# Transposes of the last token tile: SyncE's transposing DMA in the place of TensorE and ScalarE

## The chip, the cores and the metric

The kernel runs on 8 cores of one Trainium2 chip, two dies of four cores. Each core takes one sequence of the prompt batch (2048 tokens) and 16 of the 128 sample tokens, and computes on its own; nothing is exchanged. The time is device microseconds of the slowest core, the median of several runs.

## The reference, cut to what matters

One decoder layer in inference, width 1024. For each prompt token the reference computes

```
z   = rmsnorm(x, norm1_g) @ w_in            # 1792 columns: RG-LRU branch, its gate, q, k, v
rec = rglru(conv(xr)) * gelu(gr)            # a scan over the tokens
s   = q @ k.T / 8, masked to the token itself and the 128 before it, one sink logit per head
p   = softmax([s, sink])[..., :-1];  att = p @ v        # 8 query heads, 2 kv heads
h   = x + concat(rmsnorm(rec), rmsnorm(att)) @ w_out
ff  = silu(hn @ w_gate) * (hn @ w_up),  hn = rmsnorm(h, norm2_g)    # 2816 wide
y   = rmsnorm(h + ff @ w_down, final_norm_g)
```

The sample tokens go through the same layer with a cache of 128 keys and values. The outputs are y, the last 128 keys and values, and the states of the convolution and of the recurrence. Two operands have to be turned for the matmuls: the probabilities p (queries in rows, wanted with keys in rows for p @ v), and the normalised tokens hn (tokens in rows, wanted with features in rows for w_gate and w_up).

## The kernel before

**Tiles and steps.** The prompt goes through in four tiles u = 0 to 3 of 512 tokens. A step t has 68 slots; slot j of it is unit j of tile t's feed-forward layer (`ffn`): twice (h = 0, 1) 22 units of gate and up (8 matmuls of 512 columns each, L581), then 12 units of the down projection (L610). Beside the feed-forward layer of tile t, step t carries the mixing part of tile t + 1: input projection (`kv`, `q`, `rg`), recurrence, attention (`att`), `tail`, `wout`, and the norms. So the last tile, u = 3, is mixed in step t = 2, and step t = 3 is its feed-forward layer with little beside it. In the profiled execution step 2 runs from 514.1 us to 691.1 us.

**What sets the order.** `timetable(t)` lists, slot by slot, which stage of which task is emitted. `STARTS` gives the slot in which a task begins; stage k of a task is emitted k slots later. Every engine walks the same list and emits its own instructions of each stage, so each engine is a queue in program order, and semaphores tie the engines to one another. For tile 3, attention blocks m = 0 to 7 (128 queries by 4 heads by 256 keys each) begin in slots 10, 17, 20, 27, 32, 37, 42, 46.

**A block of attention** (`att`, stages): 0 scores on PE (L514), 1 mask and row minimum on DVE (L1022), 2 exponentials on ACT into P (L815), 3 eight 128x128 transposes on PE into a PSUM bank (L520), 4 a copy of that bank to PTS on ACT (L828), 5 p @ v on PE (L528), 6 division by the denominator on DVE (L1041 to L1050). P and PTS have two buffers each, used in turn by m; the exponentials of block m wait until block m - 2 has been read out of its P.

**Norm 2 of 128 tokens** (`norm` of kind n2, stages): 0 squares on ACT, 1 the root on POOL, 2 the scaled tokens on DVE into one of two XN buffers (L943), 3 eight transposes on PE (L433), 4 a copy to XT2 on ACT (L748). For tile 3 the four groups s = 0 to 3 begin in slots 53, 55, 57 and 62 of step 2. Unit 0 of step 3 needs all four. XT2 is free once gate and up of the tile before are done, which is slot 55.

**SyncE's queue (SP).** SP issues nearly all DMAs of this stretch: the bf16 weights of the feed-forward layer come from a scratch in DRAM into nine slots WF, one load (L1330) of 256 KB per unit, each issued once the unit that used the slot nine units earlier is done. A load is therefore issued eight units before its use. Rows of tile 3, the sample outputs and the cache copies go through the same queue. PSUM has eight banks: FB0 to FB3 for the feed-forward layer, MB0 to MB3 for the rest, given out in the order in which they come free.

Of the kernel before, what the change touches and what calls it, by code (L numbers as in the profile page):

```python
# [17 lines left out]
NF = 22  # L18
# [120 lines left out]
XSTG_SLOT = 10  # L139
STAGE_AT = {}  # L140


def timetable(t):
# [4 lines left out]
    u, plan = t + 1, []  # L148

    def task(start, stages, name, *args):  # L150
        plan.append((start, STAGE_AT.get((t, name), range(stages)), name, args))

# [69 lines left out]
def emit(nc, T, places):  # L222
# [113 lines left out]
    XNSLOT = norm_slots()  # L336

    def by_head(bank):
        return bank[:, 0:128].rearrange("p (c g b) -> p c g b", c=4, g=2)
# [75 lines left out]
    def pe_program(e):  # L415
# [9 lines left out]
        def norm(k, kind, u, s):  # L425
            if k == 3 and kind not in ("f", "fs"):
                R = norm_of(kind, u, s)[1]
                pe.wait_ge(*after("xn", kind, u, s))
                pe.wait_ge(*after("idb"))
                ps = bf(take(("nt", kind, u, s), "xt", kind, u, s))  # L430
                x = XN[XNSLOT[(kind, u, s)]]
                for c in range(8):
                    ins = e.transpose(ps[:, c * 128:c * 128 + R], x[0:R, c * 128:(c + 1) * 128], IDB[0:R, 0:R])  # L433
                ins.then_inc(*done("norm_t", kind, u, s))
# [9 lines left out]
        def kv(k, u):  # L444
            if k == 0:
                pe.wait_ge(*after("xt", "n1", u, 3))
                chunk(K_, ("k", u), "kt", u)
# [18 lines left out]
        def rg(k, u, a):  # L466
            b = a + 1
            if k == 0:
                pe.wait_ge(*after("xt", "n1", u, 3))
                chunk(XR_[a], ("xr", u, a), "xr", u, a)  # L470
# [28 lines left out]
        def att(k, u, m):  # L499
            i, cp = m // 2, m % 2  # L500
            if k == 0:
# [13 lines left out]
                ins.then_inc(*done("score", u, m))  # L515
            if k == 3:
                pe.wait_ge(*after("exp", u, m, 3))
# [4 lines left out]
            if k == 5:  # L522
                pe.wait_ge(*after("pts_a" if u else "pts", u, m))
                pe.wait_ge(*after("vtok", u))
# [39 lines left out]
        def ffn(j, t):  # L564
            h, jj = divmod(j, 34)
            if jj < 22:
                fl, gu = divmod(jj, 2)
                f = HF * h + fl
                if not jj and not h:
                    pe.wait_ge(*after("xt", "n2", t, 3))  # L570
                pe.wait_ge(*after(*unit_landed(t * UNITS + j)))
# [148 lines left out]
    def act_program(e):  # L720
# [3 lines left out]
        def norm(k, kind, u, s):  # L724
            src, R, so, ro, g = norm_of(kind, u, s)
            if k == 0:
# [13 lines left out]
                e.activation(JUNK[0:R, :], src, AF.Square, accum_out=SM[0:R, so:so + 1]).then_inc(*done("sq", kind, u, s))  # L740
            if k == 4 and kind not in ("f", "fs"):
                act.wait_ge(*after("norm_t", kind, u, s))
# [63 lines left out]
        def att(k, u, m):  # L806
            o = 44 + 4 * (m % 2)
            if k == 2:
                act.wait_ge(*after("nm", u, m))
                if m >= 2:  # L810
                    act.wait_ge(*after("p_t", u, m - 2))
                elif u:
                    act.wait_ge(*after("p_t", u - 1, m + 6))
                for hc in range(4):
                    e.activation(P[m % 2][:, hc * 256:(hc + 1) * 256], MB.of(("sc", u, m, hc // 2))[:, (hc % 2) * 256:(hc % 2 + 1) * 256], AF.Exp,  # L815
                                 bias=SM[:, o + hc:o + hc + 1], scale=-1.0 if u else 1.0).then_inc(*done("exp", u, m, hc))
            if k == 3:
# [3 lines left out]
                e.activation(SM[:, o + 8:o + 12], SM[:, o + 24:o + 28], AF.Exp).then_inc(*done("sinkexp", u, m))  # L821
            if k == 4 and u:
                act.wait_ge(*after("p_t", u, m))
# [97 lines left out]
    def dve_program(e):  # L921
# [3 lines left out]
        def norm(k, kind, u, s):  # L925
# [11 lines left out]
            if n:  # L937
                dve.wait_ge(*after("norm_t", *before[n - 1]))
            if g is None:
# [377 lines left out]
    def sp_program(e):  # L1317
# [57 lines left out]

        def norm(k, kind, u, s):
            if k == 4 and kind == "f":
                sp.wait_ge(*after("y", "f", u, s))
# [23 lines left out]
        def kv(k, u):  # L1402
            if k == 4 and u == NT - 1:
                sp.wait_ge(*after("kvo", 0))
                e.dma_start(out=pk_d, in_=KVOUT[:, 0, :]).then_inc(*landed("o_kv", 0))
                e.dma_start(out=pv_d, in_=KVOUT[:, 1, :]).then_inc(*landed("o_kv", 1))

        def wout(k, u, s):
            if k == 1 and u == NT - 1 and s == 3:
# [17 lines left out]
        for n in range(4):  # L1427
            load_w(n)
        walk(e, {"winc": winc, "woutc": woutc, "lead": lead, "copies": copies, "smp": smp, "norm": norm, "xres": xres, "xstg": xstg, "kv": kv, "wout": wout, "ffn": ffn})
        for s in range(4):  # L1430
# [125 lines left out]
```

## Time and profile before

| | us |
|---|---|
| median of 3 runs | 823.15 |
| lowest, highest of them | 820.73, 872.99 |
| span of the profiled execution, slowest core | 818.1 |
| spans of its eight cores | 813.7 to 818.1 |
| PE busy in the span | 731.5 (89%) |
| DVE, ACT, POOL busy | 456.2, 369.1, 194.5 |

The span runs from the first to the last instruction of a core; a run's time has a few microseconds more around it (the lowest run is 2.6 us above this span, the median 5.05 us). PE is TensorE's matmuls, PEld its weight loads, DVE VectorE, ACT ScalarE, POOL GpSimd, SPq SyncE's queue. Ends of matmuls are modelled and overlap the next start, so a cost on PE is read from start to start.

### The profile page before, as it was taken

The page shows a single profiled execution, that of the slowest core. Times are in us where ns is not written, and L with a number is a line of the kernel's source. Part 1 is how long each engine was busy: PE and PEld are TensorE (multiplying, and loading weights), DVE is VectorE, ACT ScalarE, POOL GpSimd, SP SyncE. Part 2 cuts the span into 40 slices and gives each one's busy share as a digit, 9 for nine tenths or more (in the row PEclk, how much of TensorE's full clock was granted, in tenths as well). Part 3 has the DMA queues.
Part 4 walks back from the last instruction along what each step waited for, and adds up shares of the span by engine and source line. Part 5 has one row for each costly group of instructions (what it writes and reads, how often), then busy time and mean ns, then how long its engine had stood idle before and what let it go on. Part 6 is the DMA issues. An engine that isn't in the chain of part 4 may idle for free.

```text
span 818.1 us, 14968 instructions; the slowest of 8 cores (813.7 to 818.1 us)
## 1 busy us (share of the span) xinstructions
PE 731.5 (89%) x4661; PEld 367.0 (45%) x4746; DVE 456.2 (56%) x915; ACT 369.1 (45%) x666; POOL 194.5 (24%) x376
## 2 busy tenths in 40 slices
PE   1966399988989899999898999999889999999994
PEld 1433245545435454555454555544444444444441
DVE  3698752759356464466475563485565654633333
ACT  5487644483636452365555352455734433210102
POOL 3071711233254241214162031113030010100001
PEclk9996589999899999999999999999999999999998
DMA  8996132784877998299766675465733334845542
GB/s 237 321 233 153 51 108 40 127 177 69 204 138 167 179 199 166 71 242 255 168 143 166 158 190 133 124 216 173 190 97 117 109 95 141 260 137 164 153 116 103
DMA packets 61341, 128.63 MB, mean 157 GB/s; under 512 B 7648, under 2 KB 10880, under 8 KB 61104
## 3 DMA queue, kind: packets, MB, share of 16 engines
q1 hardware_dynamic: 46432, 101.84, 40.8%
q0 software_dynamic: 14832, 25.83, 21.9%
q8 instruction: 40, 0.66, 0.3%
q14 instruction: 37, 0.30, 0.2%
HBM read 127.48 MB, written 28.12 MB: 190 GB/s over the span
## 4 chain that ended last, share of the span: by engine, by line
PE 70%; issue 7%; DVE 7%; ACT 6%; DMA 6%; POOL 2%; SPq 1%; DVEq 0%; POOLq 0%; ACTq 0%
PE FB L581 31%; PE FB L610 14%; PE MB L441 7%; PE MB L550 6%; DMA wf_scr<-WF 3%; PE FB L441 2%; DMA RES<-w_in 2%; ACT P L815 1%; DVE XC L990 1%; PE MB L433 1%; PE FB L599 1%; PE MB L520 1%; ACT L804 1%; DVE MB L1022 1%; PE MB L561 1%
## 5 line engine op out<-in xcount | busy, mean ns | idle before, releaser
L581 PE MATMUL FB<-XT,WF 128*128 128x512 bf16 x1369 | 317.5, 380 | 3.1 <-issue 0.6
L581 PEld LDWEIGHTS FB<-XT,WF 128*128 128x128 bf16 x1408 | 134.5, 98 | 159.3 <-issue 7.4
L610 PE MATMUL FB<-WF,FFT 128*128 128x512 bf16 x638 | 152.1, 384 | 3.5 <-DVE RES L1085 2.1
L847 ACT ACTIVATE TH<-FB 128x512 f32<-128x512 f32 x88 | 52.6, 598 | 167.8 <-PE FB L581 167.4
L1076 DVE SCALAR_TENSOR_TENSOR TH<-TH,FB 128x512 f32<-128x512 f32 x88 | 60.3, 685 | 119.9 <-PE FB L581 119.0
L1290 POOL DMA_DIRECT2D WF<-w_ffn x102 | 59.0, 581 | 195.9 <-PE MB L561 55.0
L610 PEld LDWEIGHTS FB<-WF,FFT 128*128 128x128 bf16 x660 | 62.2, 99 | 73.8 <-issue 8.6
L441 PE MATMUL MB<-XT,WIN 128*128 128x512 bf16 x317 | 76.7, 384 | 0.6
L1085 DVE TENSOR_TENSOR RES<-FB,RES 128x512 f32<-128x512 f32 x64 | 42.2, 690 | 60.0 <-PE FB L610 48.4
L1215 POOL TENSOR_SCALAR SM<-SM 128x1 f32<-128x1 f32 (+1 forms) x68 | 15.9, 234 | 233.7 <-ACT JUNK L740 221.4
L1078 DVE SCALAR_TENSOR_TENSOR FFT<-FB,TH 128x512 bf16<-128x512 f32 x88 | 60.9, 692 | 9.4
L815 ACT ACTIVATE P<-MB,SM 128x256 bf16<-128x256 f32 x112 | 44.1, 473 | 29.2 <-DVE SM L1022 23.2
L740 ACT ACTIVATE JUNK<-RES 128x1024 bf16<-128x1024 f32 x36 | 38.0, 1055 | 37.4 <-DVE RES L1085 25.1
L441 PEld LDWEIGHTS MB<-XT,WIN 128*128 128x128 bf16 x328 | 31.6, 99 | 35.9 <-issue 1.9
L748 ACT COPY XT<-MB 128x1024 bf16<-128x1024 bf16 x28 | 28.2, 1010 | 42.2 <-PE MB L433 42.2
L1218 POOL TENSOR_TENSOR SM<-SM,PW 128x1 f32<-128x1 f32 (+1 forms) x68 | 42.1, 620 | 10.4 <-POOL SM L1215 0.5
L1022 DVE CUSTOM_DVE_ANT_0 MB<-MB,MASK,NSINK 128x256 f32<-128x256 f32 x96 | 40.8, 486 | 2.6 <-PE MB L514 2.6
L990 DVE SCALAR_TENSOR_TENSOR XC<-XR,COLS,XC 128x512 f32<-128x512 f32 x48 | 36.1, 751 | 5.3
L1067 DVE SCALAR_TENSOR_TENSOR RES<-MB,SM,RES 128x512 f32<-128x512 f32 x28 | 20.9, 750 | 30.7 <-PE MB L550 30.7
L1266 POOL TENSOR_TENSOR SM<-SM,COLS 128x4 f32<-128x4 f32 x32 | 10.9, 342 | 97.8 <-DVE SM L1022 70.7
L433 PE MATMUL MB<-IDB,XN 128*128 128x128 bf16 (+1 forms) x232 | 19.0, 229 | 16.0 <-DVE XN L940 16.0
L1001 DVE TENSOR_TENSOR_SCAN TI<-XR,HCAR,TI 128x512 f32<-128x512 f32 x16 | 25.7, 1615 | 7.7 <-POOL TI L1241 7.6
(250 smaller groups left out, 886.5 us busy)
## 6 DMA issues: line engine op xcount, KB each, us to landing
WF<-wf_scr SPq DMA_DIRECT2D x162, 256.0 KB, 3.0
WF<-w_ffn POOLq DMA_DIRECT2D x94, 256.0 KB, 6.5
wf_scr<-WF SPq DMA_DIRECT2D x64, 256.0 KB, 6.8
RES<-xp SPq DMA_DIRECT2D x16, 512.0 KB, 8.2
y_p<-RES SPq DMA_DIRECT2D x16, 512.0 KB, 4.7
RES<-w_in SPq DMA_DIRECT2D x14, 512.0 KB, 7.4
XSTG<-xp SPq DMA_DIRECT2D x9, 512.0 KB, 8.2
RES<-w_out SPq DMA_DIRECT2D x8, 512.0 KB, 5.6
```

The lines of the kernel that those rows point to most:

```text
L441: ins = e.matmul(ps[:, :], WIN[:, ch, c, :], XT1[:, c, :], start=(c == 0), stop=(c == 7))
L550: ins = e.matmul(ps[:, :], x, WOUT[:, c, dh * 512:(dh + 1) * 512], start=(c == 0), stop=(c == 7))
L581: ins = e.matmul(FB[ib][:, :], w, XT2[:, c, :], start=(c == 0), stop=(c == 7))
L610: ins = e.matmul(FB[s][:, :], FFT[:, fl * 512 + s * 128:fl * 512 + (s + 1) * 128], w, start=(fl == 0), stop=(fl == HF - 1))
L815: e.activation(P[m % 2][:, hc * 256:(hc + 1) * 256], MB.of(("sc", u, m, hc // 2))[:, (hc % 2) * 256:(hc % 2 + 1) * 256], AF.Exp, bias=SM[: ...
L847: e.activation(TH[:, f % 2, :], FB[2 * fl % 4][:, :], AF.Tanh, scale=0.5).then_inc(*done("th", t, f))
L990: e.scalar_tensor_tensor(xc[:, :], xr[:, j:j + 512], cw(j), xc[:, :], ALU.mult, ALU.add).then_inc(*done("conv", u, c, j))
L1022: e.tensor_tensor_reduce(sc, sc, MASK[:, 0, :], scale=-1.0, scalar=NSINK[:, 4 * cp + hc:4 * cp + hc + 1], op0=ALU.add, op1=ALU.min, accum_ ...
L1076: e.scalar_tensor_tensor(TH[:, f % 2, :], TH[:, f % 2, :], 1.0, FB[(2 * fl + 1) % 4][:, :], ALU.add, ALU.mult).then_inc(*done("thu", t, f))
L1078: e.scalar_tensor_tensor(FFT[:, fl * 512:(fl + 1) * 512], FB[2 * fl % 4][:, :], 0.5, TH[:, f % 2, :], ALU.mult, ALU.mult).then_inc(*done(" ...
L1085: e.tensor_tensor(x, FB[s][:, :], x, ALU.add).then_inc(*done("add", t, h, dh, s))
L1290: e.dma_start(out=WF[:, n % NW, 0:width(n)], in_=wf_d[n % UNITS, :, 0:width(n)]).then_inc(*landed(*unit_landed(n)))
```

## The change

For tile 3 alone, SyncE issues a transposing DMA at stage 3, from P straight to PTS (block m) and from XN straight to XT2 (group s of norm 2). The transposes on PE and the copies on ACT of those stages are not emitted any more. The consumers wait on the DMA's landing. `ATT_AT` moves the last two stages of tile 3's blocks: p @ v from start + 5 to start + 7, the division from start + 6 to start + 8. In `kv` and `rg` the one wait on the fourth group of norm 1 is written as four waits on the groups. The core of the diff:

```diff
@@ -137,7 +137,7 @@
 XSTG_SLOT = 10
-STAGE_AT = {}
+ATT_AT = (0, 1, 2, 3, 4, 7, 8)
@@ -148,7 +148,7 @@
     def task(start, stages, name, *args):
-        plan.append((start, STAGE_AT.get((t, name), range(stages)), name, args))
+        plan.append((start, ATT_AT if name == "att" and args[0] == 3 else range(stages), name, args))
@@ -335,6 +335,26 @@
 
+    def p_read(u, m):
+
+        return (f"l_pt{m % 2}" if u == 3 else "p_t"), u, m
+
+    def pt_held(u, m):
+
+        return (f"l_pt{m % 2}" if u == 3 else "pts_a" if u else "pts"), u, m
+
+    def by_dma(kind, u):
+
+        return kind == "n2" and u == 3
+
+    def turned(kind, u, s):
+
+        return (f"l_{kind}t{s}" if by_dma(kind, u) else "xt"), kind, u, s
+
+    def xn_read(kind, u, s):
+
+        return turned(kind, u, s) if by_dma(kind, u) else ("norm_t", kind, u, s)
+
     def by_head(bank):
@@ -423,7 +443,7 @@
         def norm(k, kind, u, s):
-            if k == 3 and kind not in ("f", "fs"):
+            if k == 3 and kind not in ("f", "fs") and not by_dma(kind, u):
                 R = norm_of(kind, u, s)[1]
@@ -513,14 +535,14 @@
                 ins.then_inc(*done("score", u, m))
-            if k == 3:
+            if k == 3 and u < 3:
                 pe.wait_ge(*after("exp", u, m, 3))
                 ps = bf(take(("pt", u, m), "pts_a" if u else "pts", u, m))
                 for b in range(8):
                     ins = e.transpose(ps[:, b * 128:(b + 1) * 128], P[m % 2][:, b * 128:(b + 1) * 128], IDB[:, :])
                 ins.then_inc(*done("p_t", u, m))
             if k == 5:
-                pe.wait_ge(*after("pts_a" if u else "pts", u, m))
+                pe.wait_ge(*after(*pt_held(u, m)))
                 pe.wait_ge(*after("vtok", u))
@@ -566,8 +588,8 @@
                 f = HF * h + fl
-                if not jj and not h:
-                    pe.wait_ge(*after("xt", "n2", t, 3))
+                for s in range(0 if jj or h else 4):
+                    pe.wait_ge(*after(*turned("n2", t, s)))
                 pe.wait_ge(*after(*unit_landed(t * UNITS + j)))
@@ -738,7 +760,7 @@
                 e.activation(JUNK[0:R, :], src, AF.Square, accum_out=SM[0:R, so:so + 1]).then_inc(*done("sq", kind, u, s))
-            if k == 4 and kind not in ("f", "fs"):
+            if k == 4 and kind not in ("f", "fs") and not by_dma(kind, u):
                 act.wait_ge(*after("norm_t", kind, u, s))
@@ -808,9 +830,9 @@
                 if m >= 2:
-                    act.wait_ge(*after("p_t", u, m - 2))
+                    act.wait_ge(*after(*p_read(u, m - 2)))
                 elif u:
-                    act.wait_ge(*after("p_t", u - 1, m + 6))
+                    act.wait_ge(*after(*p_read(u - 1, m + 6)))
                 for hc in range(4):
@@ -819,7 +841,7 @@
                 e.activation(SM[:, o + 8:o + 12], SM[:, o + 24:o + 28], AF.Exp).then_inc(*done("sinkexp", u, m))
-            if k == 4 and u:
+            if k == 4 and 0 < u < 3:
                 act.wait_ge(*after("p_t", u, m))
@@ -935,7 +957,7 @@
             if n:
-                dve.wait_ge(*after("norm_t", *before[n - 1]))
+                dve.wait_ge(*after(*xn_read(*before[n - 1])))
             if g is None:
@@ -1374,6 +1396,11 @@
         def norm(k, kind, u, s):
+            if k == 3 and by_dma(kind, u):
+                sp.wait_ge(*after("xn", kind, u, s))
+                sp.wait_ge(*(after("win", "gr", u - 1, 3) if kind == "n1" else after("up", u - 1, NF - 1)))
+                dst = XT1 if kind == "n1" else XT2
+                e.dma_start_transpose(out=dst[:, :, s * 128:(s + 1) * 128], in_=XN[XNSLOT[(kind, u, s)]][:, :]).then_inc(*landed(*turned(kind, u, s)))
             if k == 4 and kind == "f":
@@ -1405,6 +1432,12 @@
 
+        def att(k, u, m):
+            if k == 3 and u == 3:
+                sp.wait_ge(*after("exp", u, m, 3))
+                sp.wait_ge(*(after("pv", u, m - 2) if m >= 2 else after("pv", u - 1, m + 6)))
+                e.dma_start_transpose(out=PTS[m % 2][:, :].rearrange("p (b q) -> p b q", b=8), in_=P[m % 2][:, :]).then_inc(*landed(f"l_pt{m % 2}", u, m))
+
         def wout(k, u, s):
```

On PE, around the last two blocks (m = 6 and 7) of tile 3, as the program has them in order, before (P0, PTS0 belong to even blocks, P1, PTS1 to odd ones; the names in brackets are the semaphores waited for):

```order
L520 MATMUL MB3<-IDB,P0 128x128 [waits s_exp]
L520 MATMUL MB3<-IDB,P0 128x128 x7
L581 MATMUL FB3<-XT2,WF 128x512 [waits s_wf1]
L528 MATMUL MB1<-VTOK,PTS0 128x65 [waits s_pts_a]
L528 MATMUL MB1<-VTOK,PTS0 128x65 x7
L520 MATMUL MB1<-IDB,P1 128x128 [waits s_exp,s_o1]
L520 MATMUL MB1<-IDB,P1 128x128 x7
L581 MATMUL FB3<-XT2,WF 128x512 [waits s_wf5]
L528 MATMUL MB0<-VTOK,PTS1 128x65 [waits s_pts_a]
```

and now (only every unit's first row and the rows of `att` and `tail` are shown):

```order
L603 MATMUL FB3<-XT2,WF 128x512 [waits s_wf1]
L603 MATMUL FB1<-XT2,WF 128x512 [waits s_wf3]
L559 MATMUL MB1<-IDB,O2 128x128 [waits s_o2,s_exp]
L603 MATMUL FB2<-XT2,WF 128x512 [waits s_wf4,s_ffm]
L550 MATMUL MB2<-VTOK,PTS0 128x65 [waits s_l_pt0,s_o1]
L550 MATMUL MB2<-VTOK,PTS0 128x65 x7
L603 MATMUL FB3<-XT2,WF 128x512 [waits s_wf5]
```

The transposes (L520) are gone, and p @ v of block 6 (L528, now L550) has moved two units back, to the place where block 7 used to be transposed; it waits for the landing (s_l_pt0).

On SP, the last third of step 2 (norm 2 of tile 3 is L1403, a load of weights is L1352):

```order
L1352 DMA WF<-wf_scr 128x1024 [waits s_gate]
L1403 DMA_TRANSPOSE XT2<-XN0 128x8x128 [waits s_xn,s_up]
L1352 DMA WF<-wf_scr 128x1024
L1403 DMA_TRANSPOSE XT2<-XN1 128x8x128 [waits s_xn]
L1352 DMA WF<-wf_scr 128x1024 [waits s_piece]
L1403 DMA_TRANSPOSE XT2<-XN0 128x8x128 [waits s_xn]
L1352 DMA WF<-wf_scr 128x1024 [waits s_acc]
L1352 DMA WF<-wf_scr 128x1024 [waits s_piece]
L1352 DMA WF<-wf_scr 128x1024
L1403 DMA_TRANSPOSE XT2<-XN1 128x8x128 [waits s_xn]
L1352 DMA WF<-wf_scr 128x1024 [waits s_piece]
```

Before, the loads stood there alone. Each transposing DMA stands among them in the one queue; the fourth comes behind the two loads of slot 64, which wait for PE's unit 63.

## Rows read from the trace of the kernel before

**Rows 1.** The page's first line.

```profile
span 818.1 us, 14968 instructions; the slowest of 8 cores (813.7 to 818.1 us)
```

**Rows 2.** Busy time by stretch (us and instructions), mean granted clock, DMA share, GB/s.

```profile
575.00:590.00 15.00, 12.45 (x76) 5.99 (x78) 9.33 (x22) 11.96 (x22) 0.20 (x1) 1.00 0.81 198
...
613.00:650.00 37.00, 36.23 (x218) 17.68 (x223) 22.33 (x58) 16.05 (x38) 2.99 (x9) 1.00 0.36 110
650.00:691.00 41.00, 40.79 (x227) 20.11 (x230) 19.30 (x28) 13.93 (x23) 3.69 (x10) 1.00 0.40 111
```

**Rows 3.** PE's waits, 545 to 692 us: total us, times, longest.

```profile
PE MB L528 <- ACT PTS L828: 1.3, 1, 1.3
PE MB L483 <- ACT TR L784: 1.2, 1, 1.2
PE MB L520 <- ACT P L815: 1.2, 2, 0.9
```

**Rows 4.** PE's timeline in pieces: start us, duration us, line, operation, count.

```profile
595.64 0.39 PE L514 MATMUL MB<-KT,QB 64*128 64x256 bf16 x4
...
603.95 1.06 PE L520 MATMUL MB<-IDB,P 128*128 128x128 bf16 x8
604.80 1.52 PE L610 MATMUL FB<-WF,FFT 128*128 128x512 bf16 x4
...
613.34 1.89 PE L581 MATMUL FB<-XT,WF 128*128 128x512 bf16 x8 [0.49 <-DVE RES L1085]
...
623.54 0.81 PE L550 MATMUL MB<-WOUT,REC 128*128 128x512 bf16 x3
...
642.20 0.61 PE L520 MATMUL MB<-IDB,P 128*128 128x128 bf16 x8
642.64 1.89 PE L581 MATMUL FB<-XT,WF 128*128 128x512 bf16 x8
...
650.44 0.61 PE L520 MATMUL MB<-IDB,P 128*128 128x128 bf16 x8
...
691.13 1.03 PE L581 MATMUL FB<-XT,WF 128*128 128x512 bf16 x4
```

**Rows 5.** The chain that ended last, pieces between 553 and 605 us.

```profile
563.74 0.14 DVE SM L1041
...
564.73 0.69 DVE TH L1076
...
579.75 0.57 ACT PTS L828
...
580.54 0.60 ACT TH L847
...
584.93 0.61 PE MB L520 x8
```

**Rows 6.** ACT's timeline: exponentials of blocks 3, 4 and 6.

```profile
601.92 1.57 ACT L815 ACTIVATE P<-MB,SM 128x256 bf16<-128x256 f32 x4
...
612.75 1.57 ACT L815 ACTIVATE P<-MB,SM 128x256 bf16<-128x256 f32 x4 [6.58 <-DVE SM L1022]
...
640.49 1.56 ACT L815 ACTIVATE P<-MB,SM 128x256 bf16<-128x256 f32 x4 [0.82 <-DVE SM L1022]
```

**Rows 7.** SP's timeline: the two loads of slot 64, step 2.

```profile
684.88 0.80 SPq L1330 DMA_DIRECT2D WF<-wf_scr  x2
```

**Rows 8.** The page's DMA issues: count, KB each, median us to landing.

```profile
wf_scr<-WF SPq DMA_DIRECT2D x64, 256.0 KB, 6.8
```

**Rows 9.** DMA issues of all kinds on SP, 600 to 692 us.

```profile
WF<-wf_scr SPq DMA_DIRECT2D x38, 256.0 KB, 2.7
```

**Rows 10.** DMA issues, 572 to 590 us.

```profile
WF<-wf_scr SPq DMA_DIRECT2D x5, 256.0 KB, 9.1
...
s_v<-cv SPq DMA_DIRECT2D x1, 1016.0 KB, 11.8
```

**Rows 11.** DMA issues of the whole run: the smallest transfer.

```profile
s_k<-KVOUT SPq DMA_DIRECT2D x1, 8.0 KB, 1.4
```

More of the change, by code:

```diff
@@ L445, in kv @@
             if k == 0:
-                pe.wait_ge(*after("xt", "n1", u, 3))
+                for s in range(4):
+                    pe.wait_ge(*after(*turned("n1", u, s)))
                 chunk(K_, ("k", u), "kt", u)
@@ L468, in rg @@
             if k == 0:
-                pe.wait_ge(*after("xt", "n1", u, 3))
+                for s in range(4):
+                    pe.wait_ge(*after(*turned("n1", u, s)))
                 chunk(XR_[a], ("xr", u, a), "xr", u, a)
@@ L1428, in sp_program @@
             load_w(n)
-        walk(e, {"winc": winc, "woutc": woutc, "lead": lead, "copies": copies, "smp": smp, "norm": norm, "xres": xres, "xstg": xstg, "kv": kv, "wout": wout, "ffn": ffn})
+        walk(e, {"winc": winc, "woutc": woutc, "lead": lead, "copies": copies, "smp": smp, "norm": norm, "xres": xres, "xstg": xstg, "kv": kv, "att": att, "wout": wout, "ffn": ffn})
         for s in range(4):
```

## The prediction, made before the changed kernel was run

> **What bounds the kernel now.** I read the busy times by stretch first, then PE's waits in the stretch that the change touches (step 2, to 691 us), then PE's timeline there, the chain of waits where PE does wait, and last what DMAs take from issue to landing. All times are against one execution of 818.1 us [rows 1]; the median of the runs shown lies 5.05 us above it, and I carry that distance over unchanged.
>
> In the second half of step 2 PE is the bound: it is busy 36.23 of 37 us and 40.79 of 41 us, at a granted clock of 1.00, its upper level of 2.4 GHz [rows 2]. The first half differs. From 575 to 590 us PE is busy 12.45 of 15 us [rows 2], and its waits there are for ACT: 1.3 us for the copy to PTS, 1.2 us for a tanh of the recurrence, 1.2 us for exponentials [rows 3]. So a microsecond taken off PE is worth a microsecond late in the step; early in it only what lies on the chain counts.
>
> **The change part by part.** Twelve groups of eight transposes leave PE (eight blocks, four groups of norm 2), twelve copies leave ACT, and twelve transposing DMAs of 256 KB join SP's queue.
>
> *Late transposes.* A group costs PE 0.44 us, the distance from its start at 642.20 to the next unit's at 642.64 [rows 4]. Eight groups lie after 613 us (blocks 4 to 7 and the four of norm 2): 8 x 0.44 = 3.5 us, all on the path.
>
> *Block 3.* Its group runs from 603.95 to 604.80 [rows 4], 0.85 us, at half speed after a wait of PE; on the path too. Gain 0.85.
>
> *Blocks 0 to 2.* Here the chain runs through DVE and ACT. Three pieces drop out of it. The division of block 0 stood on DVE between two scans, 563.74 to 564.73; with the stages moved back it stands behind the second scan: 0.99 us. The copy to PTS of block 1 on ACT, 579.75 to 580.54: 0.79 us. The transposes of block 2 on PE: 0.61 us [rows 5]. Sum 2.4 us. The bounds: nothing, if something else of that stretch ends last instead, and at the other end all three groups (1.3 us) and all the waits of 1.3, 1.2 and 1.2 us [rows 3], 5.0 us.
>
> *ACT.* The other eleven copies cost nothing before (PE covers them) and give nothing now.
>
> Gain so far: 3.5 + 0.85 + 2.4 = 6.8 us; between 4.4 and 9.4 us by those bounds.
>
> *The new price: how long a transposing DMA takes,* call it T, from the moment SP reaches it to its landing. The trace has no such operation. Below stands a load of the same size on the same queue in the same stretch, 2.7 us [rows 9]; above, the slowest DMA near it, 11.8 us [rows 10]; below nothing it can't be, as it is added work. I take 6.8 us, the median of the stores to wf_scr [rows 8], the only ordinary transfers of 256 KB that also read their source in SBUF; I expect the transposing to add to 2.7 about what the busier stretch adds to those.
>
> *What T may be without cost.* Before, block 6's exponentials end at 640.49 + 1.56 = 642.05 [rows 6]. Its p @ v now stands where the transposes of block 7 stood, 650.44 [rows 4]; these are gone, so PE is there 0.44 us sooner: 7.95 us of room. In the same way block 4 has 614.32 to 623.54, 8.8 us; block 3 has 603.49 to 613.34, 9.4 us [rows 4, 6]; block 2 at least 584.93 to 595.64, 10.3 us [rows 4, 5]. The other four have more. At T = 6.8 none waits, and the extra two slots of `ATT_AT` are what pays for that.
>
> Norm 2 has no such slots added. Its fourth DMA follows the two loads of slot 64, issued from 684.88 to 685.68 [rows 7], and unit 0 of step 3 starts at 691.13 [rows 4], now 0.44 us sooner: 5.0 us of room. At T = 6.8 PE stands for 1.8 us. This is the one new wait that I forecast. Everything of step 3 on PE is queued behind it.
>
> *Queues moved past.* Each transposing DMA is issued among loads that SP sends eight units ahead; at 41 us for some 18 slots [rows 2] that is 18 us against a landing of 2.7 us [rows 9], so the time that SP spends on issuing (two loads take 0.80 us [rows 7]) and a landing some 7 us late are covered, as long as T stays under about 15 us. SP's new waits for the exponentials come when they are nearly due. The cache copies stand right behind block 1's DMA, and loads beside them took 9.1 us [rows 10]; block 2's DMA falls into their tail, with 10.3 us of room. DVE's scaling of group 2 now waits for group 0's landing, three slots after its issue, about 6.8 us: with what stands behind it on DVE (wout of group 3, in slot 61) I cost that at nothing. Four PSUM banks serve fewer tiles, and p @ v takes its bank later: nothing.
>
> Sum: 818.1 - 6.8 + 1.8 = 813.1 us for this execution, and 823.15 - 5.0 = **818.2 us** for the median.
>
> **Weighing two rules.** The row makes a transpose on PE cheap: 0.44 us for eight, 55 ns each [rows 4]. The Trainium skill (VectorE: DVE Perf Modes, "The three transpose paths") gives 390 ns for one of 128x128 on TensorE and 1309 ns by DMA, and its rules say to use TensorE where a PSUM destination will do; the trace is well under its TensorE figure. By its DMA figure eight in a row would take 10.5 us, an estimate, and the sum would be 827.4 us. The Trainium skill (Advanced Engine Details and Errata, "X-Bar Transpose (TRN2)") says instead that transposing DMAs are as fast as regular ones; no row here shows it, and by it the sum would be 816.4 us, as with 2.7 us.
>
> **The rivals.**
> 1. *The eight blocks of a DMA go one after the other.* A transfer of 8 KB takes 1.4 us [rows 11], so eight in turn would take T = 11.2 us. Then block 2 waits 0.9, block 3 1.8, block 4 2.4, block 6 3.25, and step 3 starts 6.2 us late: 14.5 us lost, 823.15 - 6.8 + 14.5 = 830.9 us. For it: a transpose can't move long rows as a load does. Against it: sixteen engines share a DMA. At 11.8 us the same sum gives 833.9 us. This is also where the skill's DMA figure leads.
> 2. *Slower than before: element-wise writes.* If two-byte writes make T longer than any row here, PE waits in every block. Gain and losses are equal at T = 9.5 us (four places wait). With the five places above, 5 T - 41.45 = 6.8 + 16.5 gives the point from which it is over 2% slower: T = 13 us. At 15 us it is at least 850 us, at 20 us at least 875, and from 15 us on loads of weights held behind it in SP's queue come late too. For it: nothing in the trace reads or writes so finely, so nothing excludes it. Against it: the DMA engines are 36 to 40% busy there [rows 2].
> 3. *Faster on PE, but the chain of DVE and ACT takes it.* If the first half gives nothing and the wait at step 3 is paid, 4.4 - 1.8 = 2.6 us remain: 820.6 us. For it: PE is not the bound from 575 to 590 us. Against it: the removed pieces stand on the chain themselves [rows 5].
>
> That the change doesn't do what it says is no case here: the program's order has the transposes and copies of tile 3 gone.
>
> **How the numbers follow.** My forecast (T from 2.7 to 9.5 us, result between 813.8 and 823.2) has 0.55, rival 3 0.08, rival 1 (T from 9.5 to 13 us, up to 839.6) 0.20, rival 2 0.14. A gain beyond 2%, 16.5 us, is more than all the terms together: 0.03 for something unseen. About 2% is what a measurement of this kernel can tell from no change. So faster by over 2%: 0.03; within: 0.83; slower: 0.14. The predicted time is the forecast's, 818.2 us. Its own range is 814 to 823 us. The range for 8 in 10 goes from 812 us (the upper gain, 9.4 us, less 1.8 us and the spread of the runs) to 834 us, rival 1 at the bound of 11.8 us; left out are rival 2, the last of rival 1 and the unseen gain, about 0.2.
>
> **What would show it right or wrong.** In the changed profile: PE rows of `att` with 64 fewer matmuls and 32 fewer in norm 2; DMA_TRANSPOSE rows on SP with a landing near 7 us; no wait of p @ v for them; one wait of PE, near 2 us, before the first gate matmul of step 3; the waits for PTS and exponentials gone; step 2 shorter by about 5 us and step 3 unchanged. It is wrong if T is over 8 us (waits before p @ v of block 6, then 4 and 3), if loads land late behind a transpose, if the granted clock falls after the new wait (block 3's group shows what half speed costs: 0.85 for 0.44 us), or if PE merely waits elsewhere for ACT or DVE in the first half of the step.

## The result

| | us |
|---|---|
| kernel before: median of its runs on this chip, lowest | 823.15, 820.73 |
| changed kernel: median of 8 runs, lowest | 836.16, 815.03 |
| ratio of the changed kernel to the one before, with 95% interval | 0.9923 (0.9898 to 0.9947) |
| span of the profiled execution, slowest core | 814.2 |

The ratio is taken between runs in which no die ran at a lower clock than the other; in five of the eight runs of the changed kernel one did, which is why their median lies above it. The forecast was 818.2 us, a ratio of 0.9940; 0.9923 of 823.15 us is 816.8 us. So the change gains 6.3 us, 0.8%, within 2% of no change; the interval leaves 4.4 to 8.4 us.

The page of the changed kernel, its first line and the rows of transposes and copies that are left (the kernel before had 232 transposes of norms where 200 stand now, and 28 copies to XT):

```profile
span 814.2 us, 14790 instructions; the slowest of 8 cores (805.4 to 814.2 us)
...
L770 ACT COPY XT<-MB 128x1024 bf16<-128x1024 bf16 x24 | 24.1, 1009 | 29.3 <-PE MB L453 29.3
...
L453 PE MATMUL MB<-IDB,XN 128*128 128x128 bf16 (+1 forms) x200 | 16.6, 231 | 15.2 <-DVE XN L962 15.2
```

The span of a kernel is a blunt measure here: its slowest core is picked by step 0, which lasts 191.5 to 199.1 us on the eight cores of this one execution, and that has nothing to do with the change. The steps can be read apart on ACT: the 1st, 23rd, 45th and 67th tanh of the feed-forward layer (TH<-FB) open steps 0 to 3. For core 0 of the changed kernel, the 45th and the 67th:

```profile
519.57 0.60 ACT L869 ACTIVATE TH<-FB 128x512 f32<-128x512 f32 x1 [3.66 <-PE FB L603]
...
689.21 0.60 ACT L869 ACTIVATE TH<-FB 128x512 f32<-128x512 f32 x1 [1.72 <-PE FB L603]
```

and of core 4, the slowest, of the kernel before:

```profile
517.81 0.60 ACT L847 ACTIVATE TH<-FB 128x512 f32<-128x512 f32 x1 [3.66 <-PE FB L581]
...
693.12 0.60 ACT L847 ACTIVATE TH<-FB 128x512 f32<-128x512 f32 x1 [1.60 <-PE FB L581]
```

So step 2 lasts 169.6 us in the changed kernel and 175.3 us in the one before. The table has the mean over the eight cores of one execution of each kernel, in us. Step 2 is cut at its 8th, 12th and 16th tanh into four parts by where the transposes stand: slots 0 to 14 (block 0's), 14 to 34 (blocks 1 to 3), 34 to 42 (4 and 5), 42 to the end (6, 7 and norm 2). The table holds the experiments too; they are explained below.

| kernel | step 2 | parts | step 3 |
|---|---|---|---|
| before | 175.1 | 45.1, 52.5, 23.4, 54.1 | 124.9 |
| changed | 168.2 | 44.2, 51.0, 21.2, 51.8 | 124.9 |
| b_att_moved | 174.6 | 45.1, 53.1, 22.4, 54.0 | 124.9 |
| a_att_plain | 173.8 | 44.2, 55.3, 22.6, 51.8 | 124.9 |
| a_p_only | 169.3 | 44.2, 50.5, 21.2, 53.4 | 124.9 |
| b_copies_late | 174.7 | 45.1, 52.1, 23.4, 54.1 | 127.2 |
| a_copies_late | 168.4 | 44.2, 51.0, 21.2, 52.0 | 128.3 |
| a_copies_50 | 168.2 | 44.2, 50.2, 21.2, 52.7 | 124.9 |
| a_div_later | 166.5 | 44.2, 49.0, 21.2, 52.0 | 124.9 |
| a_best | 167.5 | 44.2, 49.6, 21.2, 52.5 | 124.9 |
| a_best_n1 | 166.6 | 44.2, 49.4, 21.2, 51.8 | 124.9 |
| a_last_twice | 171.9 | 44.2, 50.9, 21.2, 55.6 | 125.3 |
| a_twice | 183.7 | 44.2, 55.8, 21.7, 62.0 | 125.5 |
| a_thrice | 212.1 | 44.2, 60.7, 28.2, 79.0 | 125.5 |

Step 2 gave 6.9 us, step 3 nothing, and steps 0 and 1 differ by their usual scatter. What the transposing DMAs cost is in the DMA issues of the changed kernel, 545 to 692 us of core 0:

```profile
WF<-wf_scr SPq DMA_DIRECT2D x59, 256.0 KB, 3.2
...
s_k<-ck SPq DMA_DIRECT2D x1, 1016.0 KB, 10.5
s_v<-cv SPq DMA_DIRECT2D x1, 1016.0 KB, 14.1
...
PTS<-P SPq DMA_TRANSPOSE x8, 3.3
...
XT<-XN SPq DMA_TRANSPOSE x4, 4.3
```

A transposing DMA of attention lands after 3.3 us at the median, one of norm 2 after 4.3 us, a load of the same size after 3.2 us. But the eight of attention are not alike. Their row (duration on SP's queue in ns, minimum, median and maximum; then issue to landing), and PE's waits from 540 to 700 us:

```profile
L1439 SPq DMA_TRANSPOSE PTS<-P x8: 1237/1246/7341, 555.8 to 648.5; - x8
...
DMA to landing us min/median/max: 3.1/3.3/13.5
```

```profile
PE MB L550 <- DMA PTS<-P: 4.5, 1, 4.5
PE MB L536 <- ACT P L837: 1.8, 1, 1.8
PE FB L632 <- DVE FFT L1100: 0.6, 1, 0.6
```

One takes 13.5 us, and PE stands 4.5 us for it. SP's timeline shows which one, and what is ahead of it; PE's timeline shows the wait, and behind it 14 matmuls in 4.14 us where the 14 ahead of it took 3.19 (the granted clock is 0.70 from 598.6 to 604.2 us and 1.00 before and after):

```profile
576.62 1.25 SPq L1439 DMA_TRANSPOSE PTS<-P  x1
577.92 0.65 SPq L1381 DMA_DIRECT2D s_cc<-sc  x1
578.61 0.58 SPq L1382 DMA_DIRECT2D s_k<-ck  x1
579.24 0.59 SPq L1383 DMA_DIRECT2D s_v<-cv  x1
579.93 3.27 SPq L1352 DMA_DIRECT2D WF<-wf_scr  x3
584.86 7.34 SPq L1439 DMA_TRANSPOSE PTS<-P  x1
```

```profile
590.92 3.19 PE L632 MATMUL FB<-WF,FFT 128*128 128x512 bf16 x14
598.58 0.60 PE L550 MATMUL MB<-VTOK,PTS 128*128 128x65 bf16 x8 [4.47 <-DMA PTS<-P]
599.11 0.61 PE L536 MATMUL MB<-KT,QB 64*128 64x256 bf16 x4
600.05 4.14 PE L632 MATMUL FB<-WF,FFT 128*128 128x512 bf16 x14 [0.33 <-issue]
```

It is block 2's, the first transposing DMA behind the cache copies; the loads behind them have eight units of slack, and the next transposing DMA comes 20 us later. Over the eight cores block 2's landing took 6.6 to 13.5 us, and on four of them PE waited: 13.5 us gave 4.5, 11.4 gave 2.4, 10.2 gave 1.2, 10.0 gave 1.0. Each time the room, which is the landing less the wait, was 9.0 us. The landing follows the copies: the second of them (s_v) took 8.7 to 14.1 us, and block 2's DMA landed 3.0 to 5.6 us after it on every core. The waits are not all loss: without one PE stands 3.1 us for DVE a little later (below), and the cores that waited 1.0 and 1.2 us have a second part of 49.6 us, the same as the shortest of those that didn't wait.

The kernel before had waits of 1.3, 1.2 and 1.2 us for ACT in that stretch [rows 3]. Its longest wait there is not among those rows. It was for DVE, at the same additions to RES:

```profile
PE FB L610 <- DVE RES L1085: 2.1, 1, 2.1
```

So in the first half of the step PE's waits changed more than they shrank. On a core that doesn't wait for block 2, the waits for PTS and for the tanh of the recurrence are gone. But the one for exponentials went from 1.2 us in two pieces to 1.8 us (it now stands before the scores of block 2, L536), one of 0.6 us for FFT is new, and the one for DVE went from 2.1 to 3.1 us.

### The profile page after: what moved, and what is told of

It is laid out like the page before. It is cut to its first block, busy times and chain, and to the rows that moved or that the text cites. A ratio compares the mean times of both kernels' runs of the same rounds, so it can differ in the third digit from the quotient of the medians.

```text
span 814.2 us, 14790 instructions; the slowest of 8 cores (805.4 to 814.2 us)
## 1 busy us (share of the span) xinstructions
PE 729.2 (90%) x4567; PEld 363.9 (45%) x4650; DVE 455.4 (56%) x915; ACT 357.9 (44%) x654; POOL 194.3 (24%) x376
## 4 chain that ended last, share of the span: by engine, by line
PE 71%; issue 7%; DMA 6%; ACT 6%; DVE 5%; POOL 3%; SPq 1%; DVEq 0%; POOLq 0%; ACTq 0%
PE FB L603 30%; PE FB L632 15%; PE MB L461 7%; PE MB L572 5%; DMA wf_scr<-WF 3%; PE FB L461 2%; DMA RES<-w_in 2%; DMA PTS<-P 2%; PE FB L621 1%; ACT P L837 1%; DVE XC L1012 1%; PE MB L583 1%; PE MB L453 1%; PE FB L572 1%; ACT L826 1%
## 5 line engine op out<-in xcount | busy, mean ns | idle before, releaser
L632 PEld LDWEIGHTS FB<-WF,FFT 128*128 128x128 bf16 x660 | 62.9, 99 | 75.3 <-issue 10.2
L1107 DVE TENSOR_TENSOR RES<-FB,RES 128x512 f32<-128x512 f32 x64 | 42.2, 690 | 63.1 <-PE FB L632 58.4
L770 ACT COPY XT<-MB 128x1024 bf16<-128x1024 bf16 x24 | 24.1, 1009 | 29.3 <-PE MB L453 29.3
L453 PE MATMUL MB<-IDB,XN 128*128 128x128 bf16 (+1 forms) x200 | 16.6, 231 | 15.2 <-DVE XN L962 15.2
```

The lines of the kernel that those rows point to most:

```text
L632: ins = e.matmul(FB[s][:, :], FFT[:, fl * 512 + s * 128:fl * 512 + (s + 1) * 128], w, start=(fl == 0), stop=(fl == HF - 1))
L1107: e.tensor_tensor(x, FB[s][:, :], x, ALU.add).then_inc(*done("add", t, h, dh, s))
```

## The experiments

**Is it the copies?** The same edit to both kernels:

```diff
-    if t == 2:
+    if t == 3:
         task(20, 1, "copies")
```

> The changed kernel with the three cache copies issued in slot 20 of step 3 instead of slot 20 of step 2. Theory A (block 2's transposing DMA lands 13.5 us after its issue because it stands in the queue and on the DMA engines behind the 2 MB of cache copies): block 2's DMA holds SP for about 1.24 us like the others and lands in 3 to 5 us, PE's wait of 4.5 us for it and the stretch at the lower clock behind it are gone, 4.5 to 5.5 us less than the changed kernel, ratio to the kernel before 0.986. Theory B (that DMA is late for a reason of its own, the copies only stand beside it): the wait stays, ratio 0.992 as for the change. Theory C (the copies now delay the loads of step 3): a wait of PE for a load in step 3 takes what was won.

> The kernel before with the three cache copies moved in the same way; the control for a_copies_late. Theory A: before, no DMA that is waited for stands behind the copies (loads are issued eight units ahead), so nothing changes: ratio 0.999 to 1.001. Rival: the copies cost the kernel before something too (contention with loads or rows), and then a part of what a_copies_late gains is no effect of the transposing DMA: ratio below 0.997.

Measured: a_copies_late 0.9976 (0.9928 to 1.0024), b_copies_late 1.0058 (1.0016 to 1.0099). Transposing DMAs of attention in a_copies_late, core 0:

```profile
L1439 SPq DMA_TRANSPOSE PTS<-P x8: 1237/1240/1362, 571.9 to 663.1; - x8
...
DMA to landing us min/median/max: 3.0/3.1/4.0
```

The long landing and its wait are gone on all eight cores (block 2 lands after 3.1 us on each, and the slowest landing of any block is 6.3 us). On the cause theory A holds. On the gain it fails twice. Step 2 is no shorter, 168.4 us: where block 2's p @ v comes on time, PE stands 3.1 us a little later for VectorE, and a wait for the landing had only stood in its place. And step 3 is 3.4 us longer, theory C: on seven of the eight cores PE waits there for a load, 1.5 to 4.7 us. The control has the same on four cores, with step 3 2.2 us longer, so copies there cost either kernel, and its theory A (nothing changes) failed. PE's wait for a load in step 3 of a_copies_late, core 6, the longest:

```profile
PE FB L632 <- DMA WF<-wf_scr: 4.7, 1, 4.7
```

**What do the two extra slots pay for?** In a_att_plain the stages stand as before (`ATT_AT = (0, 1, 2, 3, 4, 5, 6)`), in b_att_moved the kernel before gets the change's table and nothing else.

> The changed kernel with p @ v and the division back at start + 5 and start + 6. With a landing near 3.3 us, p @ v two slots (about 4 us) earlier leaves blocks 3 to 7 some 4 to 6 us of room, enough; block 2's wait grows from 4.5 to 8 or 9 us, and the division of block 0 stands between the two scans again (up to 1 us): 3 to 5 us more than the changed kernel, ratio 0.996 to 0.998, most of it at block 2. Rival (the prediction's size of 6.8 us holds for most blocks in the end, as the landing is measured without SP's hold): waits of 1 to 3 us before several p @ v, ratio above 1.002.

> The kernel before (transposes on PE, copies on ACT) with only p @ v and the division of tile 3 two slots later. Theory: only the division of block 0 leaves the place between two scans, worth at most 1 us: ratio 0.998 to 1.000. Rival: the moved stages are most of the gain of the change, ratio 0.992 to 0.995, and the transposing DMA gives little. Second rival: PTS and the PSUM banks are held longer, and the copy of a later block waits: ratio above 1.001.

Measured: a_att_plain 1.013 (1.005 to 1.021, three runs), with step 2 at 173.8 us; b_att_moved 1.001 (0.996 to 1.006), 174.6 us. The ratio of a_att_plain says nothing about the slots. In each of its three runs two to four cores had a mean granted clock of 0.93 to 0.94, where the others had 0.95 to 0.97; in the profiled one these are cores 2 and 3, and they lose the time in step 0, which took 204.5 and 209.1 us on them. Step 2, the only one that the edit reaches, is 1.3 us shorter than in the kernel before. Without the slots the change loses 5.6 of its 6.9 us, 4.3 of them in the part with block 2; on core 6 block 2 landed after 13.7 us and PE waited 7.0 us, so the room was 6.7. Other blocks wait on some cores, 0.9 us at most (6.9 in two waits on core 7, 6.1 of them block 2's). So nearly all of what the slots pay for is one block, the one behind the copies. For a_att_plain I had expected 3 to 5 us more and found 5.6. Part 3 grew by 1.4 us, which I had not expected, and b_att_moved has its counterpart: 1.1 us less there with nothing but the move. In its second part the move alone made b_att_moved 0.6 us longer. Over the whole step it gains 0.5 us, so its rival, that the moved stages are most of the gain, fails, and 6.4 us are the transposing DMAs' with the slots that they need.

**How much is norm 2?** (`by_dma` returns False.)

> Only the probabilities by DMA; the four groups of norm 2 are transposed by TensorE and copied by ACT as before. By the prediction's term (0.44 us a group, PE the bound there, no wait for a landing): step 2 is 1.8 us longer than with the whole change (170.0 us on the mean core against 168.2), all of it in its last part, ratio 0.994 to 0.996. Rival (the fourth DMA of norm 2 does cost step 3's start something that the waits don't name): step 2 no longer than with the change.

Measured: 0.9961 (0.9926 to 0.9997). The last part of step 2 is 53.4 us on every core against 51.6 to 52.2: 1.6 us on the mean, where four groups of 0.44 are 1.8 us. Step 2 as a whole grew by 1.1 us, as its second part came out 0.5 us shorter in this execution.

**The next bound.** On cores that don't wait for block 2, here core 4, this is what PE and DVE do:

```profile
597.50 3.19 PE L632 MATMUL FB<-WF,FFT 128*128 128x512 bf16 x14
603.78 2.53 PE L632 MATMUL FB<-WF,FFT 128*128 128x512 bf16 x11 [3.09 <-DVE RES L1107]
```

```profile
598.36 2.06 DVE L1023 TENSOR_TENSOR_SCAN TI<-XR,HCAR,TI 128x512 f32<-128x512 f32 x1 [0.56 <-POOL TI L1263]
600.35 0.13 DVE L1063 TENSOR_TENSOR SM<-MB,SM 128x4 f32<-128x4 f32 x1
...
601.00 0.42 DVE L1072 TENSOR_TENSOR O<-MB,SM 128x256 f32<-128x256 f32 x1 [0.24 <-DVE SM L1065]
...
602.95 1.28 DVE L1107 TENSOR_TENSOR RES<-FB,RES 128x512 f32<-128x512 f32 x2
```

The additions to RES (L1107) free the PSUM banks that PE wants; ahead of them DVE has a scan, the division of block 2 (600.35 to 601.42) and the mask of block 3. In a_div_later that division comes one slot later:

```diff
-        plan.append((start, ATT_AT if name == "att" and args[0] == 3 else range(stages), name, args))
+        plan.append((start, ATT_AT[:6] + (9 if args[1] == 2 else 8,) if name == "att" and args[0] == 3 else range(stages), name, args))
```

> The changed kernel with the division of block 2 one slot later (start + 9). On the cores where PE does not wait for block 2's landing, it waits 3.1 us at the start of the down projection's second group for VectorE's additions to RES, which stand behind a scan, that division (1.1 us) and the mask of block 3 (1.6 us). Theory A: this wait falls to about 2 us and step 2 is 1 us shorter on those cores (165.6 to 166.7 us), unchanged on the others. Theory B (the scan, which waits for POOL, sets the time, or POOL and VectorE hold each other up there): the wait stays at 3 us. Theory C: the division then delays the scan of the next chunk and the wait moves to a later place.

Measured: 0.9914 (0.9885 to 0.9942, two runs). Core 4:

```profile
PE FB L632 <- DVE RES L1107: 2.1, 1, 2.1
```

Theory A: the wait falls by the 1.0 us of the division and doesn't come back elsewhere. The second part of step 2 is 48.6 us on six cores, where 49.6 was the shortest; three of the six waited about 2 us for block 2's landing instead, so the cores with that wait, which I had expected unchanged, gain too. The step gains 1.7 us on the mean. The other 0.7 us is no effect of the division that this run can show: long landings of block 2 and falls of the clock differ from core to core and from one execution to the next. Behind the wait for RES, PE runs at a lower granted clock for a while on some cores and not on others. Core 6 of the changed kernel, where 16 matmuls then took 6.56 us:

```profile
592.60 6.56 PE L632 MATMUL FB<-WF,FFT 128*128 128x512 bf16 x16 [3.09 <-DVE RES L1107]
```

The stretches of 6.6 us behind the wait, on core 6 and then on core 4 (the figure after the busy times, 0.54 and 1.00, is the granted clock; 1.00 is the level of 2.4 GHz, and 0.54 is nearly all at 1.2 GHz):

```profile
592.60:599.20 6.60, 6.60 (x20) 2.45 (x21) 1.65 (x2) 2.39 (x6) 1.40 (x2) 0.54 0.41 90
...
603.80:610.40 6.60, 6.60 (x45) 3.30 (x46) 2.83 (x10) 2.37 (x6) 1.54 (x3) 1.00 0.41 95
```

Core 6 has 52.5 us in that part with no wait for a landing, and core 4, the same waits and no fall, 49.6.

**Is there a place for the copies?** a_copies_50 has them in slot 50 of step 2, a_best has that and the later division.

> The changed kernel with only the copies moved to slot 50 of step 2. It separates the two edits: theory A, the landing of block 2 falls to 3 to 4.5 us on every core and PE's waits for PTS (1.0 to 4.5 us on four cores) are gone, but all cores then have the wait of 3.1 us for RES, some with a lower clock behind it, so that step 2 stays near the change's mean of 168.2 us (167 to 169.5); step 3 stays at 124.9. Theory B: without the copies in the way step 2 comes to 166.6 us, the shortest that the change showed, on every core.

> The changed kernel with the division of block 2 one slot later and the three cache copies in slot 50 of step 2, behind the last transposing DMA of attention and six slots ahead of the first of norm 2. Theory (block 2's late landing is the copies' work; the clock dips only after waits of PE near 3 us; copies among the loads of weights cost nothing where loads have 15 us and more): no wait for PTS on any core, the wait for RES at 2.1 us on all, step 2 at 165.6 to 166.3 us on every core and 124.9 for step 3, so about 2 us less than the change on the mean core and 9 us less than before: ratio 0.988 to 0.990. Rival: the copies of 2 MB reach into norm 2's transposing DMAs (six slots are 11 us, the slowest copy took 14 us) or delay loads, and step 3 starts 1 to 4 us late.

Measured: a_copies_50 0.9929 (0.9905 to 0.9954), a_best 0.991 (0.9885 to 0.9935). The rival of a_best is right. Attention no longer waits, but step 3 does for a landing of norm 2, on three cores of a_copies_50 and four of a_best; core 4 of a_copies_50:

```profile
PE FB L632 <- DVE RES L1107: 3.1, 1, 3.1
PE FB L603 <- DMA XT<-XN: 2.0, 1, 2.0
```

Step 2 stays at 168.2 us, and a_best (167.5) is no better than a_div_later alone (166.5). Of a_best's expectation the clock failed too: five of its cores have 50.2 or 50.3 us in the second part where three have 48.6, with the same wait of 2.1 us. Core 0, one of the five, and then core 6, one of the three:

```profile
598.69 5.30 PE L632 MATMUL FB<-WF,FFT 128*128 128x512 bf16 x16 [2.08 <-DVE RES L1107]
```

```profile
592.42 3.61 PE L632 MATMUL FB<-WF,FFT 128*128 128x512 bf16 x16 [2.08 <-DVE RES L1107]
```

The fall costs 1.7 us (the granted clock is 0.68 over the 5.3 us of core 0 and 1.00 on core 6), and a shorter wait did not exclude it. So the later division is worth 1.0 us where the clock doesn't fall, and a good part of what a kernel's mean shows beyond that in one execution is how many cores fell. By step 2 a_div_later is the best of the kernels run; the ratios (0.9914 and 0.9923, with overlapping intervals) can't tell it from the change.

a_best_n1 also gives norm 1 of tile 3 (step 1) to the DMA.

> The same, and norm 1 of tile 3 (in step 1) transposed by SyncE's DMA too. If PE is the bound of step 1 and the landings of 3 to 4 us are covered, step 1 is 4 x 0.44 = 1.8 us shorter (184.0 against 185.8 us, its shortest); ratio 0.986 to 0.988. Rival: in step 1 the loads and stores of weights keep SP's queue and the DMA engines busier, SP's wait for the scaled tokens delays them, and step 1 grows.

Measured: 0.9929 (0.9900 to 0.9959). The rival: step 1 grows, 189.0 us on the mean and 188.0 on the shortest core where every other kernel here has cores at 185.8. The landings are longer (3.7, 5.9 and 6.8 us, least, median and longest of norm 1 and norm 2 together on core 0), and on core 0 a wait of PE for a copy of the attention went from 0.7 to 3.8 us:

```profile
442.92 0.59 PE L559 MATMUL MB<-IDB,O 128*128 128x128 bf16 x4 [3.77 <-ACT PTS L850]
```

Why that copy is late I did not follow up. Its step 2, with the copies in slot 50 as in a_best, is 166.6 us, and one core alone waits for a landing of norm 2 (1.4 us), where a_best had four: what the copies cost from slot 50 differs between executions too.

**What T would have cost.** These three raise T on purpose: a DMA is issued again once the one before has landed. The edit of a_twice, cut; a_thrice has `range(2)`, and a_last_twice has the loop for the fourth group of norm 2 alone:

```diff
+                for _ in range(1):
+                    e.dma_start_transpose(...).then_inc(*landed("l_again", ...))
+                    sp.wait_ge(*after("l_again", ...))
                 e.dma_start_transpose(...)
```

> The changed kernel with only the fourth DMA of norm 2 issued twice, the second behind the first's landing: T about 6.8 us for that group alone, the value on which the prediction's only forecast wait rests. By the prediction PE waits 1.8 us before step 3; by the room of the change's own run (3.7 to 5.1 us from SP's reaching this DMA to step 3's first matmul) 2 to 3 us, and 1 us more where the clock falls behind it. Rival: 4 to 8 us as with all twelve doubled, if the wait there came from this DMA alone and not from those ahead of it.

> The changed kernel with each of the twelve transposing DMAs issued twice, the second after the first has landed, so the time T from SP's reaching it to the last landing is about 6.8 us, the prediction's value. By the prediction's rooms: blocks 3, 4 and 6 don't wait, step 3 starts about 2 us late (room 5.0 us less what the measured order shows, 4.5 us), block 2 waits another 4 to 8 us on the cores where the copies stand ahead of it: step 2 at 172 to 178 us. Rival (the rooms are smaller than worked out, for DVE and ACT have come nearer): waits of 1 us and more at blocks 3 to 7 too. Rival 2 (rooms larger): step 3 does not wait at all.

> The same with three in a row, T about 10.3 us. By the prediction's rooms (block 6 7.95, block 4 8.8, block 3 9.4, block 2 10.3, step 3 5.0 us): waits of 2.4, 1.5, 0.9 and 5.3 us before these, and block 2 far over 5 us because of the copies; step 2 some 10 us longer than with each issued twice, kernel ratio 1.01 to 1.03. If T is what decides and the rooms are right, the slope from the second to this run is about one us of loss per us of T and place that waits.

Measured: a_last_twice 0.9981 (0.9951 to 1.0011), a_twice 1.0103 (1.0074 to 1.0132, three runs), a_thrice 1.045 (1.035 to 1.055, two runs). SP and PE of a_last_twice, core 0:

```profile
681.96 1.24 SPq L1404 DMA_TRANSPOSE XT<-XN  x1
685.58 1.23 SPq L1406 DMA_TRANSPOSE XT<-XN  x1
```

```profile
689.02 3.18 PE L603 MATMUL FB<-XT,WF 128*128 128x512 bf16 x14 [3.04 <-DMA XT<-XN]
```

From SP's reaching it to PE's start, T is 689.02 - 681.96 = 7.1 us and the wait 3.0, so the room was 4.0 us; over the eight cores the room was 3.7 to 5.1 us, 5.1 on four of them. The cores waited 2.2 to 3.6 us, and the last part of step 2 grew by 3.8 us, what stands behind the wait included. In a_twice T is some 6.3 us for a block that lands in the usual time, and core 1 shows:

```profile
PE FB L603 <- DMA XT<-XN: 8.3, 1, 8.3
PE MB L550 <- DMA PTS<-P: 6.6, 1, 6.6
```

One wait of p @ v on this core, block 2's. On four cores block 4 waits too, up to 1.1 us; on core 0 SP reached its first DMA at 616.66 and PE started p @ v at 626.47 after 1.14 us, so the room was 8.7 us, where 8.8 was forecast, and T had become 9.8, as the two DMAs took 4.8 and 4.7 us to land. But step 3 starts 4.0 (core 4) to 9.2 us late, far over my 2 us. The fourth group's T was 8.5 to 10.8 us, as the first of its two DMAs took 5.3 to 7.7 us to land, and on seven cores SP reached it so late that 1.4 to 2.6 us of room were left: the groups of norm 2 hold each other up when each is longer, and DVE's scaling waits 3.6 us for a landing. With three in a row everything gives way (core 1):

```profile
PE MB L550 <- DMA PTS<-P: 21.1, 4, 13.2
PE FB L603 <- DMA XT<-XN: 15.4, 1, 15.4
PE FB L632 <- DMA WF<-wf_scr: 6.4, 2, 3.7
```

I had expected waits of 2.4, 1.5 and 0.9 us before blocks 6, 4 and 3; core 0 has 2.8, 5.9 and 0.9, and 1.5 before block 7. I had expected 10 us on top of a_twice and step 2 grew by 28 us, for late loads join in. SP stands still while it waits for the first landing, which one long DMA need not make it do, so I take these losses for more than a long T alone would cost; no run separates the two.

## Why the prediction came out as it did

- **Late transposes, 3.5 us.** Parts 3 and 4 of step 2 shrank by 2.2 and 2.3 us, 4.5 together. The move of p @ v alone gave 1.1 of them (b_att_moved), so 3.4 are left for the transposes. Norm 2's share was 1.6 against 1.8. This term was right, to the extent that the two effects add up.
- **Blocks 0 to 3, 2.4 + 0.85 = 3.25 us.** Parts 1 and 2 shrank by 0.9 and 1.5 us, 2.4 together. Held against the shortest core of each kernel, which is one where the clock didn't fall (51.7 and 49.6 us in part 2), they shrank by 3.1 us. So most of the gain was there, and block 2's wait and the fall of the clock took a part.
- **The waits of the first half were not read in full.** The prediction says that they are for ACT, and its upper bound adds up those alone. The longest, 2.1 us for DVE, was left out, and it is the one that grew, to 3.1 us. The wait for exponentials, which should have gone, grew too, from 1.2 to 1.8 us. That PE waits elsewhere for ACT or DVE in the first half was one of the signs of being wrong, and in part it came.
- **The division of block 0, 0.99 us of it, has no run behind it.** Part 1 is 44.2 us in a_att_plain, which has the division back between the scans, and 45.1 us in b_att_moved, which moves it and keeps the transposes: the 0.9 us of part 1 came with the transposes and the copy. The division itself ran 0.8 us into part 2 before, and part 2 got no shorter by the move alone (53.1 us against 52.5). A piece on the chain of waits was taken for a gain, without asking what would end next. What the move gives together with the transposing DMAs stays open, as block 2's wait hides it in a_att_plain.
- **T = 6.8 us was mis-sized.** It is 3.3 us at the median for attention and 4.3 us for norm 2. The load's 2.7 [rows 9] was the near row, the store's 6.8 [rows 8] the far one. Reading from SBUF, for which the store was taken, is not what makes it slow, as the transposing DMA reads there too. Here a transposing DMA of eight blocks is as fast as a load beside it (3.3 and 3.2 us). The Trainium skill (Advanced Engine Details and Errata, "X-Bar Transpose (TRN2)") says that TRN2's transpose DMAs are as fast as regular ones, and the trace agrees, with these 3.3 and 3.2 us. The 10.5 us estimated from the Trainium skill (VectorE: DVE Perf Modes, "The three transpose paths") is three times what was measured: eight blocks share the 3.3 us.
- **The wait of 1.8 us before step 3 did not come.** PE's first matmul of step 3 follows the last of step 2 with at most 0.4 us between. The forecast room of 5.0 us is what four cores of a_last_twice have (5.1); the other four have 3.7 to 4.6. Of all places this is the tightest.
- **"Block 2's DMA falls into their tail, with 10.3 us of room", costed at nothing, is the step that failed.** The rows for it were in hand: loads beside the copies took 9.1 us and the slowest copy 11.8 us [rows 10]. The 11.8 was used as the end of T everywhere and not for the one DMA that it describes. It took 6.6 to 13.5 us, the room was 9.0, and PE lost up to 4.5 us, with a lower clock behind it.
- **The rooms of blocks 3, 4 and 6** (9.4, 8.8 and 7.95 us): block 4's was 8.7 us in a_twice, and blocks 3 and 6 did not wait there. In a_thrice block 3's was 7.7 to 9.1 us, block 4's 8.3 to 8.8 and block 6's 8.3. These readings held but for block 3's, which was up to 1.7 us too large.
- **SP's issue.** Where its queue was free, a transposing DMA holds SP's queue for 1.24 us, a load 0.4 us [rows 7]. I had costed SP at nothing, and as PE had no wait for a load in step 2, that held.
- **The sum.** -5.0 us was forecast and -6.3 us measured. That they are so near is in part luck. The wait of 1.8 us did not come. The gain itself was forecast as 6.8 us and step 2 gave 6.9, but as a sum of other terms: 2.4 instead of 3.25 us in the first half, and 1.1 us in the second that the move gave and the sum did not have. At T = 6.8 us the working says 818.2 us; the kernel with T near that (a_twice) is at 1.0103, 831.6 us, with SP's standing still in it. The model counted each wait by itself. It left out that a late group of norm 2 makes the next one late, that the clock falls after a wait, and what T becomes behind the copies.
- **The rivals.** Rival 3 (the chain of DVE and ACT takes it) has a true core: once block 2 lands in time, PE waits 3.1 us for DVE, where it waited 2.1 us before the change, and moving the copies gains nothing. Rival 1 and rival 2 needed a T that didn't come, and as far as a_thrice can show it their prices were far too low: T is 9.3 us there where nothing holds it up, near the 9.5 us at which the prediction has gain and losses equal, and the kernel is 37 us (4.5%) slower than the one before.

Not settled: why the copies, and with them block 2's landing, take longer on some cores than on others that issue the same queue (the second copy took 8.9 to 15.5 us in the kernel before and 8.7 to 14.1 us here), and why the same wait, of 3.1 or of 2.1 us, is followed by a lower clock on some cores and not on others.

## What to carry to other kernels

Price a new DMA by the rows of the very place where it will stand in its queue: alone it took 3.3 us, behind 2 MB of copies 6.6 to 13.5 us. Read the longest wait of a stretch before the others. Before a wait is removed, ask what its engine would wait for next, and cut that too: here moving the copies gained nothing and moving one division 1.0 us. Where executions scatter at the start, compare the stage that was changed over all cores, and not the span or the ratio alone.

## What the hardware showed that I had not expected

- A transposing DMA from SBUF to SBUF of 128x1024 two-byte elements holds SP's queue for 1.24 us and lands 3.0 to 3.4 us after its issue, as six of attention's eight do on core 0. Packets under 512 B rose from 1466 to 14129 in the stretch of step 2 for twelve of them, some 1050 for each, and a load beside them still lands in 3.2 us.
- Behind the cache copies, issued 5.6 us before it, the same instruction held SP's queue for 7.34 us on core 0 instead of 1.24: the instruction itself stands, and the loads behind it with it. On cores 2 and 7 it held the queue for 3.7 and 3.0 us, on the other five for 1.3 to 1.8.
- The copies of 2 MB cost something wherever they stood, though not on every core: up to 4.5 us at block 2, up to 2.0 us at step 3's start from slot 50, 1.5 to 4.7 us at a load in step 3.
